# Sums of squares on VectorE ahead of the norm matmuls, and a last feed-forward block by columns, in a two-layer decoder trunk

### Which function is being tuned?

```python
def rms_norm(x, g):
    y = xf * lax.rsqrt(jnp.mean(xf * xf, axis=-1, keepdims=True) + RMS_EPS)
    return (y * g).astype(x.dtype)

def trunk_layer(...):
    h = rms_norm(x, g_pre1) * (1 + sc1) + sh1
    b_g, c_g, xc, q, k, v, gates = split(h @ w_in)
    y_conv = (b_g * short_conv(c_g * xc)) @ w_br_conv
    y_attn = window_attention(q, k, v) @ w_br_attn       # window 128, sinks, relative bias
    g_conv, g_attn = split(sigmoid(gates))
    mixed = (g_conv * y_conv + g_attn * y_attn) @ w_o
    x = x + ga1 * rms_norm(mixed, g_post1)
    h2 = rms_norm(x, g_pre2) * (1 + sc2) + sh2
    ff = square(relu(h2 @ w_ff1)) @ w_ff2
    x = x + ga2 * rms_norm(ff, g_post2)
```

### What does the change do?

In 30 norms (all pre1 and pre2, and post1 of the A tiles) ScalarE writes the squares in float, two chunks at a time for pre1 and pre2; VectorE adds the four pairs of chunks with three additions of 128x768, the last of them written in bf16; and TensorE has two statistics matmuls in place of eight. The last four output chunks of the last tile's second feed-forward product go by columns: first 256 columns of all four, then the other 128, with a norm, residual and store for each part. In the first block four gates of A, not two, stand ahead of B's projections, B's input is loaded after weight slice 8, not 10, and the work on the 128 halo tokens comes later. In the attention the exponential of the next unit's second score block stands ahead of the inverse of the denominator.

```diff
+        out += [(at["sum"][i], ("sum", pre) + nxt + (i,)) for i in range(3)]
         out.append((at["pre"], ("rms", pre) + nxt))
...
+def summed_first(which, t):
+    return which in ("pre1", "pre2") or (which == "post1" and TL[t].side == 0)
+
+AT_WO = {"rms": 1, "res": (3, 5, 7, 9), "sq": 11, "sum": (12, 12, 13), "pre": 15, "nrm": (16, 16, 17, 18)}
+AT_FF1 = {"rms": 1, "res": (3, 4, 6, 8), "sq": 9, "sum": (7, 9, 10), "pre": 13, "nrm": (13, 14, 15, 17)}
+AT_FF2 = {"rms": 1, "res": (1, 3, 5, 7), "sq": 7, "sum": (5, 7, 9), "pre": 11, "nrm": (11, 11, 13, 13)}
+AT_GATE = {"rms": 1, "res": (3, 5, 6, 8), "sq": 9, "sum": (7, 9, 10), "pre": 13, "nrm": (13, 13, 15, 16)}
...
+def last_block(chain):
+    p = []
+    for i in range(4):
+        p.append((4 * i + 1, [("fin", 4 + i, 0, 0), ("fstat", 3 + i, 0)]))
+        p.append((4 * i + 3, [("fin", 4 + i, 1, 0)]))
+    out = woven(p, chain)
+    for i in range(4):
+        out += [("fin", 4 + i, 0, 1), ("fin", 4 + i, 1, 1)]
+        out += [("fstat", 7, 0), ("frms", 0)] + [("fstat", m, 1) for m in range(4)] if i == 0 else [("fstat", 3 + i, 1)]
+        out.append(("fres", 2 * i, 0))
+    return out + [("fstat", 7, 1), ("frms", 1)] + [("fres", c, 1) for c in range(0, NCH, 2)]
...
-        events.append([("wd",) + u] + (score(units[i + 1], 1)[:1] if more else []) + [("fd",) + u] + (score(units[i + 1], 1)[1:] if more else []) + [("fo",) + u])
+        events.append([("wd",) + u] + (score(units[i + 1], 1)[:2] if more else []) + [("fd",) + u] + (score(units[i + 1], 1)[2:] if more else []) + [("fo",) + u])
...
-                extras = [(7, ("sq", "pre1", b, 0, c)) for c in range(0, NCH, 2)] + [(9, ("rms", "pre1", b, 0))]
-                extras += [(9, ("nrm", "pre1", b, 0, c)) for c in range(0, NCH, 2)]
-                plan += woven(q_k_v(a) + dense_block(a, l, gates(0, 2), 8), extras)
+                extras = [(9, ("sq", "pre1", b, 0, c)) for c in range(0, NCH, 2)] + [(9, ("sum", "pre1", b, 0, i)) for i in range(3)]
+                extras += [(11, ("rms", "pre1", b, 0))] + [(11, ("nrm", "pre1", b, 0, c)) for c in range(0, NCH, 2)]
+                plan += woven(q_k_v(a) + dense_block(a, l, gates(0, 4), 8), extras)
...
-                plan += woven(p, [(2, ("h_norm",)), (5, ("diag", group, l)), (5, ("h_aff",)), (9, ("h_kv",))])
+                plan += woven(p, [(5, ("diag", group, l)), (9, ("h_norm",)), (11, ("h_aff",)), (15, ("h_kv",))])
...
-                    wo.append((12 + m, [("dense", t, l, "wo", m)] + ([("stat", "post1", t, l, m - 2)])))
+                    wo.append((12 + m, [("dense", t, l, "wo", m)]))
+                    if not summed_first("post1", t):
+                        wo[-1][1].append(("stat", "post1", t, l, m - 2))
+                    elif m in (4, 6, 7):
+                        wo[-1][1].append(("sum", "post1", t, l, (m - 3) // 2))
...
+        def stat_of_sums(which, t, l):
+            b = BANK_D + TL[t].side
+            lo = lo_of(which, t, l)
+            claim(b)
+            pe.wait_ge(v_norm, "sum", which, t, l, 2)
+            for i in range(2):
+                ins = mm(bank(b)[:, lo:T], ones_m[:], square_sums(which, t)[:, i, lo:T], i == 0, i == 1)
+            ps_full.done(ins, ("stats", which, t, l))
...
-            elif s[0] == "rms" and s[1] in ("pre1", "pre2"):
-                for m in range(NCH):
-                    stat(*s[1:], m)
+            elif s[0] == "rms" and summed_first(s[1], s[2]):
+                stat_of_sums(*s[1:])
...
+        def summed(which, t, l, i):
+            lo = lo_of(which, t, l)
+            acc = squares(which, t, 0)
+            out = square_sums(which, t) if i == 2 else acc
+            dve.wait_ge(a_sq, which, t, l, 2 * i + 3)
+            if i:
+                dve.wait_ge(v_norm, "sum", which, t, l, i - 1)
+            v_norm.done(tt(out[:, :, lo:T], acc[:, :, lo:T], squares(which, t, i + 1)[:, :, lo:T], ALU.add), ("sum", which, t, l, i))
...
+        def fin_residual(c, part):
+            cs = PART_COLS[part]            # columns 0 to 256, then 256 to 384
+            mv, xv = mixed[1][:, c:c + 2, cs], xT[1][:, c:c + 2, cs]
+            dve.wait_ge(a_norm, "fin_rstd", part)
...
+            v_norm.done(tt(mv, mv, rstd[1][:, cs].unsqueeze(1).to_broadcast([128, 2, cs.stop - cs.start]), ALU.mult), ("fin_m", c, part))
+            dve.wait_ge(v_norm, "fin_m", c, part)
+            v_norm.done(tt(xv, mv, xv, ALU.add), ("fin_x", c, part))
...
-        sp.wait_ge(w_here[10], 10)
+        sp.wait_ge(w_here[8], 8)
         for half in range(2):
             load(x_here[1][half], xT[1], 1, half)
-        sp.wait_ge(w_here[13 % NWSLOT], 13)
+        sp.wait_ge(w_here[15 % NWSLOT], 15)
         xh_here.done(e.dma_start(out=xh, in_=xh_d), ("xh",))
```

More of the change, by code:

```diff
@@ L157, in norm_chain @@
 def norm_chain(t, l, which, at):
-    out = [(at["rms"], ("stat", which, t, l, 7)), (at["rms"], ("rms", which, t, l))]
+    out = [] if summed_first(which, t) else [(at["rms"], ("stat", which, t, l, 7))]
+    out.append((at["rms"], ("rms", which, t, l)))
     nxt = (t, l) if which == "post1" else following(t, l)
@@ L163, in norm_chain @@
     for c in range(0, NCH, 2):
-        out.append((at["res"][c + 1], ("res", which, t, l, c)))
+        out.append((at["res"][c // 2], ("res", which, t, l, c)))
         if nxt and c > 0:
-            out.append((at["res"][c + 1], ("sq", pre) + nxt + (c - 2,)))
+            out.append((at["res"][c // 2], ("sq", pre) + nxt + (c - 2,)))
     if nxt:
         out.append((at["sq"], ("sq", pre) + nxt + (6,)))
+        out += [(at["sum"][i], ("sum", pre) + nxt + (i,)) for i in range(3)]
         out.append((at["pre"], ("rms", pre) + nxt))
         for c in range(0, NCH, 2):
[L171 to L178, removed]
+            out.append((at["nrm"][c // 2], ("nrm", pre) + nxt + (c,)))
+    return sorted(out, key=lambda o: o[0])
+def summed_first(which, t):
[4 more added lines that the diff above has]
+AT_GATE = {"rms": 1, "res": (3, 5, 6, 8), "sq": 9, "sum": (7, 9, 10), "pre": 13, "nrm": (13, 13, 15, 16)}
 def woven(units, extras):
@@ L208, in ff2_block @@
     for i, m in enumerate(ms):
-        out.append((first + 4 * i + 1, [("ff2", t, l, m, 0)] + ([("stat", "post2", t, l, m - 1)] if m else [])))
+        last = (t, l) == (NTILE - 1, DEPTH - 1)
+        stat = [("fstat", m - 1, 0) if last else ("stat", "post2", t, l, m - 1)] if m else []
+        out.append((first + 4 * i + 1, [("ff2", t, l, m, 0)] + stat))
         out.append((first + 4 * i + 3, [("ff2", t, l, m, 1)]))
     return out
+def last_block(chain):
[9 more added lines that the diff above has]
+    return out + [("fstat", 7, 1), ("frms", 1)] + [("fres", c, 1) for c in range(0, NCH, 2)]
 def conv_work(a, b, l):
@@ L262, in make_plan @@
 def make_plan():
-    plan = [("sq", "pre1", 0, 0, c) for c in range(0, NCH, 2)] + [("rms", "pre1", 0, 0)]
+    plan = [("sq", "pre1", 0, 0, c) for c in range(0, NCH, 2)] + [("sum", "pre1", 0, 0, i) for i in range(3)] + [("rms", "pre1", 0, 0)]
     plan += [("mod", 0, "sc1"), ("mod", 0, "sh1")]
@@ L287, in make_plan @@
             if (group, l) == (0, 0):
-                extras = [(7, ("sq", "pre1", b, 0, c)) for c in range(0, NCH, 2)] + [(9, ("rms", "pre1", b, 0))]
-                extras += [(9, ("nrm", "pre1", b, 0, c)) for c in range(0, NCH, 2)]
-                plan += woven(q_k_v(a) + dense_block(a, l, gates(0, 2), 8), extras)
+                extras = [(9, ("sq", "pre1", b, 0, c)) for c in range(0, NCH, 2)] + [(9, ("sum", "pre1", b, 0, i)) for i in range(3)]
+                extras += [(11, ("rms", "pre1", b, 0))] + [(11, ("nrm", "pre1", b, 0, c)) for c in range(0, NCH, 2)]
+                plan += woven(q_k_v(a) + dense_block(a, l, gates(0, 4), 8), extras)
                 plan += woven(q_k_v(b), [])
-                p = dense_block(a, l, gates(2, 6)) + dense_block(b, l, gates(0, 6), 4)
-                p += dense_block(a, l, gates(6, 12), 10) + dense_block(b, l, gates(6, 12), 16)
-                plan += woven(p, [(2, ("h_norm",)), (5, ("diag", group, l)), (5, ("h_aff",)), (9, ("h_kv",))])
+                p = dense_block(a, l, gates(4, 6)) + dense_block(b, l, gates(0, 6), 2)
+                p += dense_block(a, l, gates(6, 12), 8) + dense_block(b, l, gates(6, 12), 14)
+                plan += woven(p, [(5, ("diag", group, l)), (9, ("h_norm",)), (11, ("h_aff",)), (15, ("h_kv",))])
             else:
@@ L313, in make_plan @@
                 for m in range(2, NCH):
-                    wo.append((12 + m, [("dense", t, l, "wo", m)] + ([("stat", "post1", t, l, m - 2)])))
-                wo[-1][1].append(("stat", "post1", t, l, 6))
+                    wo.append((12 + m, [("dense", t, l, "wo", m)]))
[3 more added lines that the diff above has]
+                        wo[-1][1].append(("sum", "post1", t, l, (m - 3) // 2))
+                if not summed_first("post1", t):
+                    wo[-1][1].append(("stat", "post1", t, l, 6))
```

(118 more changed lines are left out.)

### What did one profiled run look like?

One profiled execution on the slowest core, in us unless ns is written; L12 is line 12 of the kernel. 1 busy time (PEld: TensorE's weight loads), 2 busy tenths in 40 slices (PEclk: granted clock), 3 DMA queues, 4 the chain that ended last, 5 costly groups with the idle time before them and its releaser, 6 DMA issues.

```text
span 2458.8 us, 44749 instructions; the slowest of 8 cores (2451.3 to 2458.8 us)
## 1 busy us (share of the span) xinstructions
PE 2394.6 (97%) x16704; PEld 1444.3 (59%) x16704; DVE 1019.1 (41%) x1975; ACT 1001.0 (41%) x1811; POOL 246.8 (10%) x470
## 2 busy tenths in 40 slices
PE   6899999999999999999999999999999999999997
PEld 4555666665667655556665556665555666555564
DVE  1256441335551435561145644043647215465512
ACT  2444442344452445353244454244535324444421
POOL 1110111111011010011010000100000101001000
PEclk9899999999999999999999999999999999999999
DMA  9765789987668855367556465775545755635561
GB/s 187 128 109 96 119 141 148 157 144 131 115 113 138 203 99 91 66 128 118 100 91 109 71 125 104 120 174 114 100 70 87 119 100 95 106 68 89 94 105 58
DMA packets 75647, 278.42 MB, mean 113 GB/s; under 512 B 8688, under 2 KB 9840, under 8 KB 75376
## 3 DMA queue, kind: packets, MB, share of 16 engines
q0 software_dynamic: 67104, 244.35, 60.2%
q1 hardware_dynamic: 8336, 31.21, 3.8%
HBM read 509.60 MB, written 14.17 MB: 213 GB/s over the span
## 4 chain that ended last, share of the span: by engine, by line
PE 87%; DVE 4%; DMA 4%; issue 2%; ACT 2%; POOL 0%; DVEq 0%; ACTq 0%; SPq 0%; POOLq 0%
PE pall L568 87%; DMA wslot<-w_in 2%; DVE att L1019 1%; DVE big L1019 1%; DVE hu L1019 1%; DMA wslot<-w_ff 1%; DMA xT<-xin 1%; DVE hu L1053 1%; ACT att L951 0%; ACT L893 0%; ACT L935 0%; POOL wslot L1312 0%; ACT att L956 0%; DVE xT L1019 0%; ACT rstd L893 0%
## 5 line engine op out<-in xcount | busy, mean ns | idle before, releaser
L568 PE MATMUL pall<-hu,wslot 128*128 128x384 bf16 (+2 forms) x7776 | 1284.5, 323 | 16.0 <-DVE hu L1053 7.9
L568 PEld LDWEIGHTS pall<-hu,wslot 128*128 128x128 bf16 x7776 | 753.2, 98 | 501.6 <-issue 51.2
L568 PE MATMUL pall<-big,wslot 128*128 128x384 bf16 (+3 forms) x5512 | 901.0, 318 | 5.7 <-DVE big L1019 4.7
L568 PEld LDWEIGHTS pall<-big,wslot 128*128 128x128 bf16 x5512 | 526.4, 98 | 333.7 <-issue 15.5
L1019 DVE TENSOR_TENSOR big<-big 128x384 bf16<-128x384 bf16 (+2 forms) x481 | 166.2, 353 | 328.7 <-ACT big L937 313.7
L937 ACT ACTIVATE big<-pall 128x384 bf16<-128x384 f32 (+1 forms) x384 | 178.2, 481 | 244.6 <-PE pall L568 242.4
L1019 DVE TENSOR_TENSOR att<-att,Etab 128x1024 bf16<-128x1024 f32 (+1 forms) x144 | 171.4, 1193 | 182.0 <-ACT att L951 181.5
L1019 DVE TENSOR_TENSOR big<-pall,big 128x384 bf16<-128x384 f32 (+1 forms) x288 | 151.4, 542 | 146.2 <-PE pall L568 120.2
L904 ACT ACTIVATE sqr<-pall 128x384 bf16<-128x384 f32 (+1 forms) x96 | 46.3, 482 | 379.3 <-PE pall L568 379.3
L1019 DVE TENSOR_TENSOR hu<-hu,rstd 128x768 f32<-128x768 f32 (+1 forms) x96 | 89.3, 930 | 237.2 <-ACT rstd L895 237.2
L1312 POOL DMA_DIRECT2D wslot<-w_ff x192 | 101.4, 529 | 838.8 <-PE pall L568 838.5
(11 more groups left out here) (90 smaller groups left out, 1075.5 us busy)
## 6 DMA issues: line engine op xcount, KB each, us to landing
wslot<-w_ff POOLq DMA_DIRECT2D x192, 512.0 KB, 10.5
wslot<-w_in POOLq DMA_DIRECT2D x150, 512.0 KB, 9.5
wslot<-w_ada POOLq DMA_DIRECT2D x48, 512.0 KB, 12.4
wslot<-w_brc POOLq DMA_DIRECT2D x24, 512.0 KB, 7.4
wslot<-w_bra POOLq DMA_DIRECT2D x24, 512.0 KB, 6.5
wslot<-w_o POOLq DMA_DIRECT2D x24, 512.0 KB, 6.9
xT<-xin SPq DMA_DIRECT2D x12, 768.0 KB, 12.3
yout<-xT SPq DMA_DIRECT2D x24, 384.0 KB, 10.0
```

What stands on the lines that cost most here:

```text
L568: return pe.e.matmul(out, lhsT=lhsT, rhs=rhs, start=start, stop=stop, **kw)
```

### How fast was the old version?

| | |
|---|---|
| time, median of 3 runs | 2465.1 us (2462.94 to 2573.11) |
| profiled execution | 2460.34 us; span of its slowest core 2458.8 us |
| TensorE (PE) busy | 2394.6 us, 97%, 16704 matmuls |
| VectorE (DVE) busy | 1019.1 us, 41%, 1975 instructions |
| ScalarE (ACT) busy | 1001.0 us, 41%, 1811 instructions |
| granted TensorE clock, mean | 0.991 |
| the chain that ended last | PE 87%, DVE 4%, DMA 4%, issue 2%, ACT 2% |

### What happened to the run time?

The kernel needs nearly the same time, 0.46% less.

The changed kernel takes 2451.74 us (median of 7 runs) against 2465.1 us. Some executions on this chip are disturbed and much longer, so undisturbed ones alone are compared, by a ratio where there are enough of them (here 0.9954, with a 95% interval of 0.994 to 0.9968, or 11 us) and by their times otherwise.

The account below looks back on a forecast made before the run. The prediction took TensorE, busy 97% of the span, to bound the kernel. Its terms were -27 (matmuls) + 4 (new waits) - 2 (end) - 3 (start) - 1 (exponential) = -29 us, giving 2436 us, range 2426 to 2449.

Parts of the forecast that it names:

- The matmuls that go: Statistics matmuls in 30 norms: 180 go, 168 of them count at 0.163 us each, 27 us less.
- New waits: 90 additions of about 0.96 us mostly fit VectorE's idle time; chains ending shortly before the next matmuls cost 4 us.
- The exponential ahead of the inverse: In the attention, the exchange can touch only part of the 8.7 us of waits; 1 us less.
- The end: Last block by columns: about 4 us saved behind the last matmul, 2 us back for split matmuls, net 2 us less.
- The charge of 2 us for splitting the columns: Last block: 256 and 128 column matmuls together 0.181 us, 0.01 to 0.02 us above a whole one, 128 times.
- The start: Around B's first norm, waits of 4.1 and 5.5 us; two more A gates and B's earlier load fill perhaps 3 us.

### Why was the prediction wrong: the sums' waits ate their gain, and the small parts were the large ones?

**The main cause of the measured outcome.** The kernel became 11 us faster through the two parts that were taken for small. The exchange of exponential and inverse alone, put into the kernel before, gave a ratio of 0.9963, 9 us. The last block by columns gives 5.2 us from the last block's up projection to the end, the same in every trace that has it (0.4 us of it also in the traces that keep the old last block). The sums on VectorE, taken for the main gain, brought nothing and cost about 4 us net (the ratio is 0.994 without them, 0.9954 with them, with intervals that overlap): with all of the change but the sums the kernel took 2446.71 us, against 2451.74 us with them, and with the sums alone 2462.3 and 2464.0 us, against 2459.7 to 2463.6 us before.

**The matmuls that go: 27 us forecast.** This term was right as a count and nearly so as busy time: with the sums TensorE is busy 2367.1 us, without them 2389.5 us, 22.4 us less. Part of the missing 5 us can be the clock: after a wait of 2.14 us in the last pair the granted clock was 0.50 for 3 us on one core, and eight matmuls took 2.77 us in place of 1.46; how much it is over the span stays open.

**New waits: 4 us forecast.** This is the step that failed. The prediction took VectorE's 41% busy share as room for 90 more operations. Against the kernel without sums, TensorE is idle 27.7 us more (83.1 against 55.4), which is more than the matmuls saved. The additions stand between the last square and the two statistics matmuls, and TensorE now gets there sooner, by the matmuls that are gone. The average over the span says nothing about that place. In the last pair, where VectorE also scales the sample columns, the statistics waited 2.14 us in each layer.

Two runs say what makes these waits. When two of three additions were left out (so that the norms summed half of the features), TensorE's waits for the sums and the merged chunks fell from 25.2 to 14.3 us and the time by about 14 us: the amount of VectorE's work is a large part. When the additions were put earlier in every block, the 2.14 us wait went and others came (1.22 us ahead of the merged chunks, 2.38 us ahead of the normed ones); the last pair took 2.3 us less and the middle pair 1.8 us more than in the changed kernel, and the whole the same time. So the place counts too. What stays open are the waits for the normed chunks in the last pair: on one core they are 2.4 us without sums, 8.8 us with three additions and still 10.0 us with one, so the additions alone do not make them. There TensorE comes sooner, and the norm itself stands one place later in the order; neither was tried by itself.

**Where it pays and where it does not.** With the traces cut at the last ReLU of every block, medians over the cores, the sums gave 6.4 us in the middle pair (-8.3 us against before with them, -1.9 without), and cost 5.0 us in the last pair; in the first block they cost 2.4 us and in the second 3.6 us, where the cores of one execution differ by as much. With the sums in the middle pair alone and the rest of the change the kernel took 2440.5 and 2441.1 us, 20 us less than the kernel before beside it (2459.6 to 2461.6), where the whole change gains 11. The second block's first tile has matmuls of 256 columns, not 384, so TensorE reaches the statistics sooner; that this is why the sums cost there was argued, and not tried.

**The exponential ahead of the inverse: 1 us forecast, 9 us measured.** The prediction said that it could touch only part of the 8.7 us that TensorE waits for VectorE's writes. It took 6.2 us of them away (2.5 us are left), so the term was mis-sized by reading one wait without its chain. The chain was in the trace: the inverse on ScalarE waits for VectorE, the exponential stood behind it, VectorE waited 2.75 us for that exponential, and a convolution's bank, next in VectorE's order, was emptied late, so that TensorE waited 1.99 us for it. ScalarE and VectorE take their work strictly in order, as the Trainium skill says on "TensorE: Matmul & The Clock Gate" (Architectural detail); the trace agrees, for VectorE's emptying of the bank began only as the late multiply ended. Some 3 us of the 9 stand in no wait that the profile lists. Most of that is busy time: the same 16704 matmuls in the same order took 2392.1 us with the exchange and 2394.6 us before. Behind the wait of 1.99 us eight matmuls took 1.67 us on one core; with the exchange the wait is 0.42 us there, and the eight take 1.05 us.

**The end: 2 us forecast, 5.2 us measured.** The direction was right, and the size was not. The tail behind the last matmul fell from 12.4 to 7.1 us. The charge of 2 us for splitting the columns was too high: it divided busy time by the count (0.118 + 0.063 us), which holds the latency at the end of each run of matmuls. From start to start, 33 matmuls of 256 columns take 2429.27 - 2425.67 = 3.60 us and 33 of 128 columns 2440.42 - 2438.58 = 1.84 us, together 5.44 us, against 5.36 us for 33 whole ones before (2431.86 to 2437.22); over four chunks that is 0.3 us.

**The start: 3 us forecast.** All of the change but the sums gained 2.7 us in the first block, but the exchange alone gained 1.2 us there, so the new order of the first block brings some 1.5 us, in a stage where the cores of one execution differ by 3 to 6 us. With the sums only 0.3 us is left: ahead of the first statistics TensorE waits 5.5 us for the additions. How much the earlier load of B's input does was not tried by itself.

### What carries over to other kernels?

Work taken from the busiest engine is gained only if what replaces it is done when that engine arrives, and it now arrives sooner: read the idle time of the engine that gets the work in that stage, not its share of the span, and move the work only in stages that have the room (here one pair of three). When a wait is taken away, look for it at the engine's next input before it is booked as gained. Look at each short wait of the busiest engine for the operation that stands in the way two engines back; exchanging two operations of an engine that is 41% busy gave more than taking out 180 matmuls. Price matmuls in a stream from start to start, and the last norm and store as a chain of its own.

### What did the runs show of the hardware?

A short wait of TensorE can cost more than its length, and need not. In the changed kernel the same wait of 2.14 us stands 16 times, in two layers on eight cores. On one core the granted clock in the next 3 us was 0.50 in one layer and 1.00 in the other, and eight matmuls of 384 columns took 2.77 us and 1.46 us, though TensorE had been busy alike before (0.86 and 0.87 of 3 us). Over all 16 places the next matmuls started 0.23 to 0.32 us apart in nine and 0.16 us apart in seven. And splitting a matmul's columns into 256 and 128 cost almost nothing in a stream (5.44 us against 5.36 for 33), although the weights are loaded twice.
